# Reading the moving operand of the rounded matmuls in reverse instead of in two interleaved halves

### What does this kernel compute?

```python
def swiglu(h, wg, wu, wd):
    return (jax.nn.silu(h @ wg) * (h @ wu)) @ wd

for li in range(DEPTH):
    x = x + 0.5 * swiglu(rmsnorm(x, norm_ffn1[li]), ffn1_w_gate[li], ffn1_w_up[li], ffn1_w_down[li])
    h = rmsnorm(x, norm_mix[li])
    y = even_mixer(h, ...) if li % 2 == 0 else pool_mixer(h, ...)   # projections w_in, w_out; pool_w_in
    x = x + y
    x = x + 0.5 * swiglu(rmsnorm(x, norm_ffn2[li]), ffn2_w_gate[li], ffn2_w_up[li], ffn2_w_down[li])
y = rmsnorm(x, final_norm)
```

### What was edited?

The parts of the activations are written in natural token order, by plain copies, scalings and subtractions. The matmuls read the moving operand from the last token to the first, and write the output columns from the last to the first, so that the result lies in natural order again. The number and size of all instructions stay.

```diff
-        def sides(a):
-            return a.rearrange("p (n two) -> p two n", two=2)
-        def placed(a):
-            return a.rearrange("p (two n) -> p two n", two=2)
-        def in_turns(a):
-            return a.rearrange("p (two n) -> p n two", two=2)
...
-                    A.copy(placed(x_hi[:, k, :]), sides(O[:, k, :])).then_inc(st("o_hi"), 1)
+                    A.copy(x_hi[:, k, :], O[:, k, :]).then_inc(st("o_hi"), 1)
...
-                out, src = XH[:, d * TOK:(d + 1) * TOK], x[:, d, :]
-                if n < 6:
-                    out, src = placed(parts(n)[0][:, d, :]), sides(src)
-                nc.scalar.activation(out, src, ACT.Identity,
+                out = parts(n)[0][:, d, :] if n < 6 else XH[:, d * TOK:(d + 1) * TOK]
+                nc.scalar.activation(out, x[:, d, :], ACT.Identity,
...
-                    nc.scalar.copy(a_hi[:, bass.ds(f, 2), :].rearrange("p a (two n) -> p a two n", two=2),
-                               pr[:, :, :].rearrange("p a (n two) -> p a two n", two=2)).then_inc(ahi_done, 1)
+                    nc.scalar.copy(a_hi[:, bass.ds(f, 2), :], pr[:, :, :]).then_inc(ahi_done, 1)
...
-                V.tensor_tensor(placed(x_lo[:, k, :]), sides(O[:, k, :]), placed(x_hi[:, k, :].bitcast(F32)), ALU.subtract)\
+                V.tensor_tensor(x_lo[:, k, :], O[:, k, :], x_hi[:, k, :].bitcast(F32), ALU.subtract)\
...
-                nc.vector.scalar_tensor_tensor(placed(lo[:, d, :]), sides(x[:, d, :]), par[:, 8 * n + d:8 * n + d + 1],
-                                               placed(hi[:, d, :].bitcast(F32)), ALU.mult, ALU.subtract)\
+                nc.vector.scalar_tensor_tensor(lo[:, d, :], x[:, d, :], par[:, 8 * n + d:8 * n + d + 1],
+                                               hi[:, d, :].bitcast(F32), ALU.mult, ALU.subtract)\
...
-                    nc.vector.tensor_tensor(a_lo[:, bass.ds(f, 2), :].rearrange("p a (two n) -> p a two n", two=2),
-                                            pr[:, :, :].rearrange("p a (n two) -> p a two n", two=2),
-                                            a_hi[:, bass.ds(f, 2), :].bitcast(F32).rearrange("p a (two n) -> p a two n", two=2),
-                                            ALU.subtract)\
+                    nc.vector.tensor_tensor(a_lo[:, bass.ds(f, 2), :], pr[:, :, :],
+                                            a_hi[:, bass.ds(f, 2), :].bitcast(F32), ALU.subtract)\
...
-                hi, lo = in_turns(hi), in_turns(lo)
+                out, hi, lo = out[:, ::-1], hi[:, ::-1], lo[:, ::-1]
                 mm(out, wh, hi, start=first, stop=False)
                 mm(out, wh, lo, start=False, stop=False)
                 return mm(out, wl, hi, start=False, stop=last)
...
-                    outs = [ps[:, bank + j, 0:TOK] for j in range(2)]
+                    outs = [ps[:, bank + j, 0:TOK][:, ::-1] for j in range(2)]
...
-                            mm(outs[j], w_hi[:, s, cols(y, j)], in_turns(xw_hi[:, k, :]), start=k == 0, stop=False)
+                            mm(outs[j], w_hi[:, s, cols(y, j)], xw_hi[:, k, ::-1], start=k == 0, stop=False)
```

More of the change, by code:

```diff
@@ L1951, in pieces @@
                         for j in range(2):
-                            mm(outs[j], w_hi[:, s, cols(y, j)], in_turns(xw_lo[:, k, :]), start=False, stop=False)
+                            mm(outs[j], w_hi[:, s, cols(y, j)], xw_lo[:, k, ::-1], start=False, stop=False)
                         pe.wait_ge(*formed(lo_done, "lo_part", s, y))
                         for j in range(2):
-                            ins = mm(outs[j], w_lo[:, s, cols(y, j)], in_turns(xw_hi[:, k, :]), start=False, stop=k == KD - 1)
+                            ins = mm(outs[j], w_lo[:, s, cols(y, j)], xw_hi[:, k, ::-1], start=False, stop=k == KD - 1)
                     return ins
```

### Where does the old version spend its time?

One profiled execution on the slowest core, in us unless ns is written; L12 is line 12 of the kernel. 1 busy time (PEld: TensorE's weight loads), 2 busy tenths in 40 slices (PEclk: granted clock), 3 DMA queues, 4 the chain that ended last, 5 costly groups with the idle time before them and its releaser, 6 DMA issues.

```text
span 945.4 us, 21003 instructions
## 1 busy us (share of the span) xinstructions
PE 933.4 (99%) x8294; PEld 918.4 (97%) x8294; DVE 660.4 (70%) x895; ACT 518.3 (55%) x717; POOL 117.9 (12%) x185
## 2 busy tenths in 40 slices
PE   9999999999999999999999999999999999999998
PEld 9999999999998889999999999999999899999998
DVE  6876665589987887766764496767546987667543
ACT  7555543577785855654543474554436365545434
POOL 4810000110023402000000020006002020000001
PEclk9999999999999999999999999999999999999999
DMA  8665577555454535656556646656664546566651
GB/s 276 210 230 190 193 228 239 185 191 173 154 173 119 148 120 189 214 181 211 198 189 199 200 167 233 203 191 228 201 199 138 179 144 216 180 207 203 194 194 48
DMA packets 49838, 178.03 MB, mean 188 GB/s; under 512 B 5953, under 2 KB 5969, under 8 KB 49761
## 3 DMA queue, kind: packets, MB, share of 16 engines
q1 hardware_dynamic: 46368, 165.50, 52.8%
q0 software_dynamic: 3120, 11.35, 4.0%
q10 hardware_dynamic: 288, 0.32, 0.1%
HBM read 171.19 MB, written 6.52 MB: 188 GB/s over the span
## 4 chain that ended last, share of the span: by engine, by line
PE 86%; DVE 7%; ACT 2%; issue 1%; DMA 1%; POOL 1%; SPq 0%; DVEq 0%; ACTq 0%; POOLq 0%
PE ps L1892 27%; PE ps L1894 27%; PE ps L1893 27%; DVE w_lo L1328 2%; DVE xw_lo L1349 1%; POOL hn L2113 1%; DVE x L1337 1%; PE ps L1680 1%; DVE PT L1296 1%; ACT w_hi L652 1%; ACT xw_hi L664 1%; DMA x<-in_x 1%; PE ps L1716 0%; DMA raw<-in_ffn_w_gate 0%; ACT hn L657 0%
## 5 line engine op out<-in xcount | busy, mean ns | idle before, releaser
L652 ACT CAST w_hi<-raw 128x1024 fp32r<-128x1024 f32 x308 | 319.4, 1044 | 342.7 <-PE ps L1894 330.8
L1328 DVE TENSOR_TENSOR w_lo<-raw,w_hi 128x1024 fp32r<-128x1024 f32 x308 | 374.8, 1233 | 149.4 <-ACT w_hi L652 147.4
L1892 PE MATMUL ps<-xw_hi,w_hi 128*128 128x264 f32 x1440 | 399.5, 277 | 1.3 <-DVE w_lo L1328 1.2
L1893 PE MATMUL ps<-xw_lo,w_hi 128*128 128x264 f32 x1440 | 397.4, 276 | 0.0
L1894 PE MATMUL ps<-xw_hi,w_lo 128*128 128x264 f32 x1440 | 397.4, 276 | 0.0
L1892 PEld LDWEIGHTS ps<-xw_hi,w_hi 128*128 128x128 f32 x1440 | 272.1, 189 | 4.1 <-issue 2.1
L1893 PEld LDWEIGHTS ps<-xw_lo,w_hi 128*128 128x128 f32 x1440 | 272.2, 189 | 0.1
L1894 PEld LDWEIGHTS ps<-xw_hi,w_lo 128*128 128x128 f32 x1440 | 272.2, 189 | 0.0
L1892 PE MATMUL ps<-a_hi,w_hi 128*128 128x264 f32 x704 | 194.3, 276 | 0.0
L1893 PE MATMUL ps<-a_lo,w_hi 128*128 128x264 f32 x704 | 194.3, 276 | 0.0
L1894 PE MATMUL ps<-a_hi,w_lo 128*128 128x264 f32 x704 | 194.3, 276 | 0.0
(11 more groups left out here) (379 smaller groups left out, 795.0 us busy)
## 6 DMA issues: line engine op xcount, KB each, us to landing
raw<-in_ffn_w_down SPq DMA_DIRECT2D x88, 512.0 KB, 4.3
raw<-in_ffn_w_gate SPq DMA_DIRECT2D x87, 512.0 KB, 4.2
raw<-in_ffn_w_up SPq DMA_DIRECT2D x87, 512.0 KB, 4.2
raw<-in_w_in_even SPq DMA_DIRECT2D x32, 512.0 KB, 4.2
raw<-in_w_out_even SPq DMA_DIRECT2D x8, 512.0 KB, 3.6
raw<-in_pool_w_in SPq DMA_DIRECT2D x8, 512.0 KB, 4.3
out<-SBUFS POOLq DMA_DIRECT2D x4, 512.0 KB, 4.1
x<-in_x SPq DMA_DIRECT2D x4, 264.0 KB, 5.4
```

The source lines that it names most:

```text
L652: nc.scalar.copy(w_hi[:, w % SPL, :], raw[:, w % RAW, :]).then_inc(hi_done, 1)
L1328: nc.vector.tensor_tensor(w_lo[:, w % SPL, :], raw[:, w % RAW, :], w_hi[:, w % SPL, :].bitcast(F32), ALU.subtract).then_inc(lo_done, 1)
L1892: mm(out, wh, hi, start=first, stop=False)
L1893: mm(out, wh, lo, start=False, stop=False)
```

### How long did it take before?

| what | before |
|---|---|
| median of 3 runs | 947.03 us (946.54 to 947.12) |
| the profiled execution's own time | 947.12 us |
| its span | 945.4 us |
| PE busy | 933.4 us (99%), 8,294 matmuls |
| DVE busy | 660.4 us (70%) |
| ACT busy | 518.3 us (55%) |
| granted TensorE clock, mean | 0.999 |
| share of the chain that ended last | PE 86%, DVE 7%, ACT 2% |
| of it xw_lo (line 1349) and xw_hi (line 664) | 1.0% and 0.5% |

### What was predicted before the run?

The prediction took TensorE to bound the kernel, busy for 99% of the span, with its spacing kept. Savings of 1.6 us at the seams gave 947.0 - 1.6 = 945.4 us, range 942 to 966.

### Faster or slower?

Slower: a run takes 5.3% more time than it did.

The changed kernel takes 997.04 us (996.75 to 997.65) against 947.08 us for the kernel before: 1.053 times as long, 95% interval 1.0512 to 1.0547. It lost 50.0 us.

The account below looks back on a forecast made before the run.

Parts of the forecast that it names:

- its spacing of 112.5 ns: Gate and up products of an FFN: 264 columns take 112.5 ns, expected to stay so with descending read and write.
- strongest other way: TensorE streams the reversed order slower: 7.5 us per nanosecond, a second 2.5 ns gives 966 us; slower by over 0.2%: 0.35.
- 1.6 us off at the seams: Seams between layers: xw_lo saves 1.7 us, xw_hi 0.3, part taken up by the residual; 1.6 us taken off.
- fall by 0.1 us without its stride: VectorE's xw_lo at the seams: 0.1 us less a piece, some 17 pieces on the chain, 1.7 us in all.
- the 36 expected: ScalarE's xw_hi at the seams: 538 ns to 502 in natural order, 0.036 us a piece, 0.3 us in all.

### Why was the prediction wrong?

**The step that failed.** The prediction took it that TensorE would keep its spacing of 112.5 ns from one product's start to the next, because in a reversed read neighbours stay neighbours. It did not keep it: 120.0 ns a product in the kernel after, and 7,488 x 7.5 ns = 56.2 us is the loss of 50.0 us and the some 6 us that came back in shorter waits of TensorE and in its other matmuls. The prediction looked for what the direction could cost, and the kernel before did not read in the natural direction at all; it read two places half a row apart by turns. That is what the change took away.

**The main cause, shown.** The kernel lost 50.0 us because its 7,488 rounded matmuls now read their columns in unit step, each column the neighbour of the one before, instead of from two places by turns. It is not the direction: the changed kernel with natural, upward reads and writes took 1002.67 us, and the kernel before turned to read and write downward, still by turns, took 947.17 us. Nor the storage: natural storage with the read by turns kept (the same work, the columns then come out in another token order) took 946.36 us against 947.16. It is the read in unit step itself. Put by itself behind the kernel, with nothing else running, a row of products took 113 ns a product by turns and 120 to 127 ns in unit step, upward or downward. The Trainium skill, on the page "TensorE: Matmul & The Clock Gate", section "Back-to-back issue gap", gives columns / 2.4 + 2.5 ns as the gap of isolated warm matmuls, with no share for weight loads; the products by turns agree, though each loads its weights (112.5 ns at 264 columns, 215.8 at 512), those in unit step do not (120 ns and more, 233.3).

**What lies behind it, as far as the rows go.** This is a reading of the rows, argued and not shown. TensorE behaves as if it fetched the columns as two streams, the odd and the even places of the order, each paying for what its own step touches. In rows of products put behind the kernel, two distant places by turns took 113, 122, 180 and 236 ns at steps of one, two, three and four columns within each place; a single place read at every second, third, fourth or eighth column, where each of two streams would step by four columns and more, stayed at 225 to 240. So from two to four columns each further column of step costs 56 to 58 ns, and then it ends: as if a stream took whole lines of four fp32 columns, with 33 lines more for each column of step, at 57 / 33 = 1.7 ns a line. Read by turns at a step of one, a stream of 132 columns touches 33 lines, an estimated 65 ns (57 less than the 122 at a step of two), well under the 112.5 ns that such products took. In unit step each stream skips every second column and touches 66 lines, some 122 ns, just above it: by this reading the fetch, not the multiplication, then sets the spacing. The Trainium skill, page "SBUF — State Buffer", section "Door 1: The DMA port swizzle", says that SBUF has 16-byte lines and that two hits in a line are needed to hide its latency; a line of four fp32 columns agrees with the end of the rise at a step of four, but if there are two streams, two hits a line were not quite enough here, at 7.5 ns a product and more. The two streams are worked out from these rows and not seen directly. They do not cover runs that jump: pairs by turns took 170 ns and four places by turns 142, where a new line for every column would give some 236. Nor do they say why unit step varies from 120 to 127 ns.

**The rival.** The prediction's strongest other way, that TensorE streams the reversed order slower, at 7.5 us for each nanosecond, was the right place. Its price was near: 50.0 us for 7.5 ns are 6.7 us for each. Its size was mis-set: 2.5 ns were assumed, 7.5 were measured. And its reason does not hold, since plain upward order is no faster.

**What was to be gained.** The prediction took 1.6 us off at the seams, where one layer part hands over to the next, most of it from xw_lo, the remainder of the activation that VectorE forms, which was to fall by 0.1 us without its stride. It did not fall: 610 ns against 607, and 595 with the natural storage alone. The stride was not what made it long. One line tells the least, the middle and the most of the 40 instructions, in the kernel before and in the kernel after:

```profile
L1349 DVE SCALAR_TENSOR_TENSOR xw_lo<-x,par,xw_hi x40: 482/534/979, 4.8 to 764.1; 128x264 fp32r<-128x264 f32 x40
L1336 DVE SCALAR_TENSOR_TENSOR xw_lo<-x,par,xw_hi x40: 480/535/981, 4.9 to 804.0; 128x264 fp32r<-128x264 f32 x40
```

In the kernel before, the twelve that ran with no GpSimd instruction beside them took 483 to 497 ns, with the stride, about as long as the 483 ns of the unstrided instruction that the prediction compared them with; the other 28 took 656 ns on average (counted in the trace, where GpSimd's spans are rough). No run took the GpSimd work away, so that it is the reason is not shown. xw_hi, the part that ScalarE rounds, did fall, by 28 ns of the 36 expected.

And TensorE hardly waited at the seams. In the kernel before, at the one from 546 us, a product started every 0.11 us while the chain ran through xw_lo; the first gap came at its end:

```profile
550.49 0.28 PE L1893 MATMUL ps<-xw_lo,w_hi 128*128 128x264 f32 x1
550.60 0.28 PE L1894 MATMUL ps<-xw_hi,w_lo 128*128 128x264 f32 x1
550.80 0.38 PE L1892 MATMUL ps<-xw_hi,w_hi 128*128 128x264 f32 x1
```

That is 0.09 us more than the usual distance of two starts. Added up from the starts, such waits of TensorE for an xw_lo come to 0.7 us in the whole kernel, and 1.4 with the late start right behind each. A chain that runs through an engine does not say how long the others wait for it. The storage alone moved the kernel by 0.8 us, with an interval that holds zero.

### What carries over to other kernels?

An odd-looking access pattern in a dense matmul stream is itself a term of the sum: before it is taken away, price its absence, for instance with a row of equal products for each pattern behind the kernel. For fp32r products of 264 and 512 columns, reading two places by turns, each in unit step, took 112.5 and 215.8 ns, while a plain row cost 7 to 13% more. Storing the operand with even and odd columns in two halves makes this possible, and storing it in natural order instead gained no time that these runs could tell from none.

### What was not expected?

- Plain order upward is slower than downward: 1002.67 us against 997.04 for the changed kernel. In the rows unit step varies from 120 to 127 ns (a start at column 8 took 123 ns). Direction and place are not all of it: the same row, upward from column 0, took 126.7 ns in one kernel and 121.7 in the other. So the difference of the two kernels cannot be put down to the direction, and why unit step varies was not settled.
- Every second column costs twice the time, 236 ns, and every fourth or eighth about as much (240 and 225 ns).
- Products of 128 columns took 111 ns in either pattern, (5.5 - 0.274) / 47, nearly as long as 264 columns by turns.
- VectorE did not mind the stride of two: a_lo took 703 ns with it and 704 without. ScalarE did a little: a_hi took 698 ns with it and 628 without.
